# A hybrid two-layer model on one core: the rows of the routed experts are picked on chip by one-hot matmuls instead of through DRAM

**Profile.** How to read it: one execution, slowest core, us unless ns; L and a number is a source line. 1 busy time by engine, 2 the same in 40 slices (tenths; PEclk the granted TensorE clock), 3 DMA queues, 4 the chain that set the end, 5 groups by cost and what they waited for, 6 DMA issues and landing times. The chain is left out here.

```text
span 2626.7 us, 43611 instructions
## 1 busy us (share of the span) xinstructions
PE 2123.4 (81%) x16471; PEld 1406.4 (54%) x16471; DVE 722.0 (27%) x1857; ACT 503.3 (19%) x1115; POOL 147.9 (6%) x174
## 2 busy tenths in 40 slices
PE   5999999995984777777777889999757777777767
PEld 4466666665434555555554455544445555555543
DVE  1555555553013111111112235540221111111122
ACT  3233333331111000000003323330200000000031
POOL 1111111111001000000001000000010000000010
PEclk8999999995997767777677999999966677677779
DMA  3733323322506999999984111113369999999831
GB/s 84 103 72 88 85 87 93 94 46 70 197 23 248 385 384 379 378 388 390 388 325 159 49 43 30 30 57 154 129 251 374 380 383 385 384 379 377 319 136 40
DMA packets 213675, 549.17 MB, mean 209 GB/s; under 512 B 69968, under 2 KB 149712, under 8 KB 196848
## 3 DMA queue, kind: packets, MB, share of 16 engines
q1 hardware_dynamic: 184240, 514.64, 55.5%
q10 hardware_dynamic: 24768, 16.94, 2.1%
q0 software_dynamic: 4608, 16.78, 1.7%
HBM read 502.51 MB, written 45.78 MB: 209 GB/s over the span
## 5 line engine op out<-in xcount | busy, mean ns | idle before, releaser
L480 PEld LDWEIGHTS bank<-w_ring,xT 128*32 128x32 f32 x8064 | 355.1, 159 | 72.9 <-issue 53.4
L480 PE MATMUL bank<-w_ring,xT 128*32 128x128 f32 x8064 | 387.3, 372 | 1.2 <-DVE xT L523 1.2
L1632 PE MATMUL bank<-hT,w_ring 128*128 128x512 f32 x768 | 343.6, 598 | 0.0
L464 PE MATMUL bank<-ident,big 32*128 32x32 f32 x256 | 85.1, 415 | 283.2 <-DMA big<-rows_in 283.2
L498 PE MATMUL bank<-w_ring,hTe 128*32 128x256 f32 x2016 | 230.4, 603 | 39.9 <-DVE hTe L537 39.9
L464 PEld LDWEIGHTS bank<-ident,big 32*128 32x128 f32 x256 | 70.0, 320 | 321.2 <-DMA big<-rows_in 257.2
L1286 PE MATMUL bank<-w_ring,big 128*128 128x512 f32 x512 | 224.1, 601 | 6.9 <-PEq L1555 5.9
L1632 PEld LDWEIGHTS bank<-hT,w_ring 128*128 128x128 f32 x768 | 142.9, 192 | 160.6 <-issue 159.9
L527 DVE TENSOR_TENSOR um<-bank,half 128x128 f32<-128x128 f32 x128 | 37.3, 291 | 614.9 <-ACT sg L554 614.9
L558 ACT ACTIVATE y<-bank 128x256 f32<-128x256 f32 x128 | 49.1, 383 | 712.4 <-PE bank L498 705.2
L1286 PEld LDWEIGHTS bank<-w_ring,big 128*128 128x128 f32 x512 | 98.5, 193 | 132.5 <-issue 132.5
(11 more groups left out here) (303 smaller groups left out, 2423.3 us busy)
## 6 DMA issues: line engine op xcount, KB each, us to landing
w_ring<-in_moe_w_gate_up SPq DMA_DIRECT2D x127, 2048.0 KB, 20.0
w_ring<-in_moe_w_down SPq DMA_DIRECT2D x127, 1024.0 KB, 22.1
big<-rows_in SPq DMA_DIRECT2D x129, 128.0 KB, 22.1
rows_out<-y ACTq DMA_DIRECT2D x516, 32.0 KB, 6.6
w_ring<-in_gdn_w_in SPq DMA_DIRECT2D x16, 1024.0 KB, 6.7
rows_in<-rank SPq DMA_DIRECT2D x8, 1536.0 KB, 10.0
w_ring<-in_gdn_w_in SPq DMA_DIRECT2D x16, 512.0 KB, 4.8
w_ring<-in_ple_w_gate SPq DMA_DIRECT2D x2, 4096.0 KB, 12.9
```

The source lines that it names most:

```text
L464: pe.matmul(g.bank[j][:, 0:SLOTS], m.xs[i][:, 0::KD], g.ident[0:SLOTS, 0:SLOTS], start=True, stop=True)
L480: last = pe.matmul(g.bank[2 + j][32 * q:32 * q + 32, 0:P].rearrange("p (h c) -> p h c", h=2), m.xT[j][:, k, :], w[:, q], start=k == 0, sto ...
L1632: last = pe.matmul(g.bank[PROJ[tile]][:, :], weights(tile)[:, k, :], g.hT[:, k, :], start=k == 0, stop=k == KD - 1)
```

**Timings so far.**

- time before, median of 3: 2616.61 us (2613.53 to 2617.29)
- the profiled execution: 2628.38 us, its span 2626.7 us
- busy TensorE matmul, weight load: 2123.4 us (81%), 1406.4 us (54%)
- busy VectorE, ScalarE, GpSimd: 722.0 us (27%), 503.3 us (19%), 147.9 us (6%)
- mean granted TensorE clock: 0.831 of full speed
- expert stages, TensorE at work: about 838 to 1390 us and 1935 to 2518 us

**Reference program.**

```python
h = rms_norm(x, norm_ffn_g[i])                    # 512 x 1024
p_group = softmax(ht @ w_router_group)            # 8 groups, the best one is taken
p_exp = softmax(e_logits[the group])              # 8 experts in it, the best two are taken
expert_idx = g_idx * 8 + e_local                  # 512 x 2
expert_w = g_prob * e_prob
xd = zeros(n_rows, d).at[dest].set(ht[tok_sorted])        # rows sorted by expert
for each block xb of an expert e:
    gu = xb @ w_gate_up[e]                        # 1024 x 512
    out = (silu(gu[:, :256]) * gu[:, 256:]) @ w_down[e]   # 256 x 1024
x = x + segment_sum(out[dest] * w_sorted, tok_sorted)
```

**Change tried.**

`rows_in`, its zeroing, the scatter and the reads back are gone. For each pass of four experts (128 slots) VectorE builds a table `sel` of 4 x 128 columns on each partition (`select`): a column is 1 where the token's slot number, for one of its two experts, is that slot. TensorE multiplies each 128-column part of the normalized rows by this table, summed over the four token tiles (`dispatch`), which gives the turned rows of four experts at a time; VectorE multiplies them by the gain into `xT` in two halves (`turned`). The matmuls for the next pass lie between those of the present one, for three, three and two of the eight parts behind the first, second and third expert. The overflow blocks are picked in the same way, 32 slots at a time, inside their own stage. The core of the diff:

```diff
 def zero_rows(sp, m, n):
 
 
-    rows = m.xd[bass.ds(ZERO_ROWS * n, ZERO_ROWS), :]
-    sp.dma_start(rows.rearrange("(p r) (a c) -> p (r a) c", p=P, a=4),
-                 m.zeros.unsqueeze(1).to_broadcast([P, 4 * ZERO_ROWS // P, 256])).then_inc(m.rows_zeroed, 16)
     rows = m.yd[bass.ds(P * n + EXPERTS * SLOTS, P), :]
     sp.dma_start(rows.rearrange("p (a c) -> p a c", a=4),
                  m.zeros.unsqueeze(1).to_broadcast([P, 4, 256])).then_inc(m.rows_zeroed, 16)
...
     m.destf = sb("destf", [P, 2, T])
+    m.iota_s = g.iota_s
     m.dest = [sb(f"dest{k}_{t}", [P, 1], U32) for k in range(2) for t in range(T)]
     m.cmp = g.big[0:1, 4096:4096 + OVER * EXPERTS].rearrange("p (b e) -> p b e", b=OVER)
     m.tblf = sb("tblf", [1, OVER + 1])
     m.tbl = sb("tbl", [1, OVER + 1], I32)
-    m.xT = [sb(f"xT{i}", [P, KD, SLOTS]) for i in range(2)]
+    free = g.big[:, 4096:8192]
+    m.xT = [free[:, 1024 * i:1024 * (i + 1)].rearrange("p (k s) -> p k s", k=KD) for i in range(2)]
+    m.sel = free[:, 2048:2560].rearrange("p (t s) -> p t s", t=T)
+    m.sel1 = free[:, 2560:3072].rearrange("p (t s) -> p t s", t=T)
+    m.destq = sb("dest_now", [P, 2, T])
...
     m.dn = [g.w[:, i, GU:GU + DN].rearrange("p (i d) -> p i d", i=2) for i in range(NBUF)]
 
     m.gu.append(g.hT[:, :, :].rearrange("p k (a f) -> p (k a) f", f=2 * FF))
     m.dn.append(sb("last_down", [P, 2, D])[:, :, :])
 
-    m.xd = nc.dram_tensor("rows_in", [ROWS, D], F32, kind="Internal").ap()
     m.yd = nc.dram_tensor("rows_out", [ROWS, D], F32, kind="Internal").ap()
...
@@ -394,8 +393,11 @@
             for k in range(2):
                 done(dve.tensor_tensor(m.tmp[:, :, :], m.rank[:, :, :], m.oh[k][:, :, :], ALU.mult))
                 done(dve.tensor_reduce(m.destf[:, k, :], m.tmp[:, :, :], AX, ALU.add))
+            done(dve.tensor_copy(m.destq[:, :, :], m.destf[:, :, :]))
+            for k in range(2):
                 for t in range(T):
-                    dve.tensor_copy(m.dest[k * T + t][:, :], m.destf[:, k, t:t + 1]).then_inc(rows, 1)
+                    count[0] += 1
+                    dve.tensor_copy(m.dest[k * T + t][:, :], m.destf[:, k, t:t + 1]).then_inc(vs, 1)
 
             done(dve.tensor_tensor(m.cmp[:, :, :], cs[0:1, :].unsqueeze(1).to_broadcast([1, OVER, EXPERTS]),
                                    g.iota_b[0:1, :].unsqueeze(2).to_broadcast([1, OVER, EXPERTS]), ALU.is_le))
@@ -403,13 +405,22 @@
             done(dve.tensor_scalar(m.tbl[:, 0:OVER], m.tblf[:, 0:OVER], EXPERTS - 1.0, None, ALU.min))
             done(dve.tensor_scalar(m.tbl[:, OVER:OVER + 1], cs[0:1, EXPERTS - 1:EXPERTS], 0.0, None, ALU.max))
 
-        @block.gpsimd
-        def _(pool):
-            for i in range(2 * T):
-                pool.wait_ge(rows, i + 1)
-                pool.indirect_dma_start(m.xd, bass.IndirectOffsetOnAxis(ap=m.dest[i][:, 0:1], axis=0),
-                                        g.xn[:, i % T, :], None).then_inc(sent, 16)
-            pool.wait_ge(sent, 16 * 2 * T)
+
+def select(dve, m, slots, step, count, free=None):
+
+
+    iota = m.iota_s[:, 0:slots].unsqueeze(1).to_broadcast([P, T, slots])
+
+    def of(k):
+        return m.destq[:, k, :].unsqueeze(2).to_broadcast([P, T, slots])
+    if free:
+        dve.wait_ge(*free)
+    dve.tensor_tensor(m.sel[:, :, 0:slots], iota, of(0), ALU.is_equal).then_inc(step, 1)
+    dve.tensor_tensor(m.sel1[:, :, 0:slots], iota, of(1), ALU.is_equal).then_inc(step, 1)
+    dve.wait_ge(step, count + 2)
+    dve.tensor_tensor(m.sel[:, :, 0:slots], m.sel[:, :, 0:slots], m.sel1[:, :, 0:slots], ALU.add).then_inc(step, 1)
+    dve.tensor_scalar(m.destq[:, :, :], m.destq[:, :, :], -float(slots), None, ALU.add).then_inc(step, 1)
+    dve.wait_ge(step, count + 4)
 
 
...
+    def is_int(v, n):
+        return isinstance(v, int) and v == n
 
     with nc.Block() as block:
         @block.sync
         def _(sp):
-            for i in range(NBUF):
-                sp.dma_start(m.xs[i], m.xd[SLOTS * i:SLOTS * (i + 1), :]).then_inc(xs_in[i], 16)
-
             def load_turn(it, weights=NBUF):
-                for i in range(NBUF):
+                for i in range(weights):
                     last = NBUF * (it - 1) + i + 1
-                    if i < weights:
-                        sp.wait_ge(S["gu"], last)
-                        load_expert(sp, m, a, layer, i, NBUF * it + i, loaded[i], (S["dn"], last))
-                    else:
-                        sp.wait_ge(S["dn"], last)
-                    sp.dma_start(m.xs[i], m.xd[bass.ds(SLOTS * (NBUF * it + i), SLOTS), :]).then_inc(xs_in[i], 16)
+                    sp.wait_ge(S["gu"], last)
+                    load_expert(sp, m, a, layer, i, NBUF * it + i, loaded[i], (S["dn"], last))
 
             with sp.Fori(1, PASSES - 1) as it:
                 load_turn(it)
...
-                return NBUF if i == NBUF - 1 and isinstance(it, int) and it == PASSES - 1 else i
-
-            def rows(it, i):
-                j = i % 2
-                pe.wait_ge(xs_in[i], 16 * (it + 1))
-                if not (isinstance(it, int) and it == 0 and i < 2):
-                    pe.wait_ge(S["xT"], NBUF * it + i - 1)
-
-                pe.matmul(g.bank[j][:, 0:SLOTS], m.xs[i][:, 0::KD], g.ident[0:SLOTS, 0:SLOTS], start=True, stop=True)
-                for k in range(1, KD):
-                    last = pe.transpose(g.bank[j][:, SLOTS * k:SLOTS * (k + 1)], m.xs[i][:, k::KD],
-                                        g.ident[0:SLOTS, 0:SLOTS])
-                last.then_inc(S["xt"], 1)
-
-            def gate_up(it, i):
+                return NBUF if i == NBUF - 1 and is_int(it, PASSES - 1) else i
+
+            def dispatch(it, ks):
+
+
+                if 0 in ks:
+                    pe.wait_ge(S["sel"], 4 * it + 4)
+                for k in ks:
+                    if k % 4 == 0 and not is_int(it, 0):
+                        pe.wait_ge(S["xT"], 2 * (it - 1) + k // 4 + 1)
+                    for t in range(T):
+                        last = pe.matmul(g.bank[k // 4][:, P * (k % 4):P * (k % 4 + 1)], g.xn[:, t, k::KD], m.sel[:, t, :],
+                                         start=t == 0, stop=t == T - 1)
+                    if k % 4 == 3:
+                        last.then_inc(S["xt"], 1)
+
+            def gate_up(it, side, i):
                 j, buf = i % 2, buffer(it, i)
                 pe.wait_ge(loaded[buf], 32 if buf == NBUF else 32 * (it + 1))
-                pe.wait_ge(S["xT"], NBUF * it + i + 1)
-                if not (isinstance(it, int) and it == 0 and i < 2):
+                if i == 0:
+                    pe.wait_ge(S["xT"], 2 * it + 2)
+                if not (is_int(it, 0) and i < 2):
                     pe.wait_ge(S["um"], NBUF * it + i - 1)
                     pe.wait_ge(S["sg"], NBUF * it + i - 1)
                 for k in range(KD):
                     w = m.gu[buf][:, k, :].rearrange("p (h q c) -> p q h c", h=2, q=4)
                     for q in range(4):
                         last = pe.matmul(g.bank[2 + j][32 * q:32 * q + 32, 0:P].rearrange("p (h c) -> p h c", h=2),
-                                         m.xT[j][:, k, :], w[:, q], start=k == 0, stop=k == KD - 1)
+                                         m.xT[side][:, k, SLOTS * i:SLOTS * (i + 1)], w[:, q], start=k == 0, stop=k == KD - 1)
                 last.then_inc(S["gu"], 1)
 
...
@@ -499,29 +508,41 @@
                                          m.dn[j][:, n, 256 * q:256 * (q + 1)], start=n == 0, stop=n == 1)
                 last.then_inc(S["dn"], 1)
 
-            def turn(it):
+            def turn(it, side):
                 for i in range(NBUF):
-                    rows(it, i)
-                    if not (isinstance(it, int) and it == 0 and i == 0):
+                    gate_up(it, side, i)
+                    if not (is_int(it, 0) and i == 0):
                         down(it, i)
-                    gate_up(it, i)
-
-            turn(0)
-            with pe.Fori(1, PASSES - 1) as it:
-                turn(it)
-            turn(PASSES - 1)
+                    if not is_int(it, PASSES - 1):
+                        dispatch(it + 1, ((0, 1, 2), (3, 4, 5), (6, 7), ())[i])
+
+            dispatch(0, range(KD))
+            turn(0, 0)
+            turn(1, 1)
+            with pe.Fori(1, PASSES // 2 - 1) as h:
+                turn(2 * h, 0)
+                turn(2 * h + 1, 1)
+            turn(PASSES - 2, 0)
+            turn(PASSES - 1, 1)
             down(PASSES, 0)
 
-        def vector_turn(dve, it):
-            first = isinstance(it, int) and it == 0
+        def vector_turn(dve, it, side):
+            def turned(it, side, h):
+
+                dve.wait_ge(S["xt"], 2 * it + h + 1)
+                if not is_int(it, 0) and not is_int(it, 1):
+                    dve.wait_ge(S["gu"], NBUF * (it - 1))
+                dve.tensor_tensor(m.xT[side][:, 4 * h:4 * (h + 1), :], g.bank[h][:, :].rearrange("p (k s) -> p k s", k=4),
```

(65 more changed lines are left out.)

**After the run.** New time over old: 1.0329, so slower.

The kernel became slower: 2701.45 us (median of 4 runs, 2694.45 to 2705.97) against 2615.07 us (2611.89 to 2617.29) of the kernel before on the same chip. The ratio is 1.0329, with a 95% interval of 1.0303 to 1.0354. The profiled execution spans 2699.1 us.

What follows compares the result with a forecast made beforehand. The prediction took the DMA engines to stay the bound in the expert stages: -43 (row reads) + 6 (stage starts) + 10 (overflow block) - 2 (zeroing) = -29 us, forecast 2588 us, range 2568 to 2630.

Steps and rivals of the forecast that it cites:

- The DMA engines are the bound: Expert stages: DMA engines, busy throughout at 384 GB/s, set the pace before the change and stay the bound after it.
- A row read is worth its bytes, 0.34 us for an expert: Expert stages: without the rows in, an expert falls from 8.87 to 8.53 us, 43 us less for 128 experts.
- The dispatch costs TensorE 3.0 us for an expert: Expert stages: 64 instructions for four experts at 0.19 us each, about 3.0 us an expert, replacing 1.6 us of turning.
- VectorE has room: Expert stages: VectorE can take its added work; no time was put on it.
- The clock rises as TensorE idles less: Expert stages: TensorE's clock should rise from 0.70 towards the 1.00 of the dense stretch.
- TensorE needs 8.1 us for an expert, just below the DMA engines' 8.53: Expert stages: TensorE's 6.6 us an expert becomes about 8.1 at clock 0.70, under the DMA engines' 8.53 us.
- The start and the overflow block: Stage starts: about 3 us worse in each layer, 6 us; layer 1's overflow block: about 10 us more.
- What the zeroing is worth: Delta stage: taking the zeroing out gives at most 2 us.
- The strongest way to the other side, about 2680 us: Dispatch loads and matmuls don't hide each other, clock stays 0.70: TensorE bounds at about 9.3 us an expert; slower: chance 0.16.

**Why the prediction was wrong.**

The main cause of the measured outcome: TensorE, not the DMA engines, came to set the pace of the expert stages. A pass of four experts takes it 37.8 us, while the DMA engines would need 30.9. It spends 16.0 of the 37.8 us on the dispatch and waits 4.4 us for VectorE's `turned`. With the new matmuls' weights taken from adjacent columns (the same count and shapes, but other features than the gate/up weights belong to, so a wrong result) the kernel took 2459.22 us, and with VectorE's turning and slot table moved ahead of its wait for the fourth expert, and nothing else, 2566.38 us, against 2701.45 us with the change as it stands and 2615 us before it. Either one is enough to turn a loss of 3.3% into a gain, the second into one of 1.85% (interval of the ratio 0.9764 to 0.9867). The first of these kernels also had no overflow block, some 27 us; the expert stage of layer 0 alone took 481.7 and 516.2 us against 586.6 us after and 552.5 us before.

Point by point:

- **"The DMA engines are the bound" before: right.** They were full at 384 GB/s, and putting the row reads back onto a variant with adjacent weights and the earlier turning brought the rate from 424 back to 384 GB/s and the stage from 482.5 to 546.2 us. That they'd stay the bound after the change is what failed: the dispatch's price and the wait for VectorE, below, put TensorE's pass above theirs.
- **A row read is worth its bytes, 0.34 us for an expert: a term mis-sized, on the favourable side.** Put back alone with their zeroing, the 128 KB reads cost 1.14 us by the rates and 1.0 us by the length of the stage. Without them the rate is 424 GB/s, and the floor of an expert is 7.73 us and not 8.53. The gain at stake was 133 us as measured (128 x 1.14 = 146 by the rates) and not 43.
- **The dispatch costs TensorE 3.0 us for an expert: the step that failed first.** It costs 16.0 / 4 = 4.0 us. The price of 0.19 us for an instruction was taken from the transposes of the norm stage, which read the same tile with the same step. The dispatch instructions take 0.25 us, at full clock too, and with adjacent weights 0.12 at full clock. The trace of before had the better comparison: in the overflow block 16 instructions of real matmuls with the same step of 32 bytes took 4.00 us, 0.25 each. The prediction quotes these 4 us but calls them transposes. In the expert stage a matmul's strided load took 320 ns, that of a transpose of the same tile 226 ns (busy us, mean ns of one):

```profile
L605 PEld LDWEIGHTS bank<-ident,big 32*128 32x128 f32 x16 | 3.9, 329 | 5.6 <-issue 5.6
L466 PEld LDWEIGHTS bank<-ident,big 32*128 32x128 f32 x896 | 132.8, 226 | 0.0
L464 PEld LDWEIGHTS bank<-ident,big 32*128 32x128 f32 x256 | 70.0, 320 | 321.2 <-DMA big<-rows_in 257.2 <-issue 64.1
```

So here transposes were no measure for matmuls with the same step. Why a transpose's load is shorter no run shows.

- **"VectorE has room": the step that failed with it.** It is idle for most of the stage, but busy shares don't show order. The last half of the rows is turned behind the fourth expert's `h2`, and that waits for ScalarE, which is issuing stores. This costs TensorE 4.4 us in each pass, and 2.6 us more because it runs at the lower clock after it. With the turning and the table moved ahead, 135 us went, though a wait of about 2 us in each pass stayed. This could be read from the diff: the four lines of `turned` and `select` stand after two waits that they don't need.
- **The clock rises as TensorE idles less: right.** It rose from 0.70 to 0.88 and, without the wait, to 0.95.
- **TensorE needs 8.1 us for an expert, just below the DMA engines' 8.53: the total was right by luck, the comparison wrong.** TensorE was busy for 8.0 us, since the higher clock took off about what the dearer dispatch put on. But an expert took it 9.45 us: the sum counted busy time alone and put the waits at nothing, and they are 1.5 us, 1.1 of them for `turned`. A wait for `hTe` of 0.3 us in each expert was there before the change too.
- **The start and the overflow block: right in kind.** The start of a stage costs about 4 us (3 were said), the overflow block 13 us (10 were said). What the zeroing is worth doesn't show: the transposes ahead of layer 0's routing start at 786.83 us before and 782.58 after, but between 774.0 and 784.4 in six variants; two variants measured on one occasion came to them at 774.5 us with the zeroing and at 774.0 without it.
- **The strongest way to the other side, about 2680 us: it is what happened, for half of its reason.** Its 9.3 us of TensorE for an expert match the measured 586.6 / 63 = 9.31. It had loads and matmuls that don't hide each other, which is near to the slow strided load, though with adjacent columns the same instructions took half as long. It also had the clock staying at 0.70, which it didn't; the wait for VectorE took that place. It was given a chance of 0.16, too little for a sum that left 8.1 us of work in 8.53 us, with a borrowed price for its largest term.

**What to carry to other kernels.**

When work moves from the DMA engines to TensorE, price the new matmuls from instructions of the same kind whose stationary operand has the same step in memory, not from transposes. Busy time is not the time that a pass takes: add the waits of the engine's own chain before comparing it with the other bound, above all when the two lie as near as 8.1 and 8.53 us. Look in each engine's program order for what stands ahead of the operation that the critical engine will wait for: an idle engine can still be late by a chain of waits. Small transfers in a full DMA queue can cost more than their bytes, here three times as much, so what their removal is worth has to be measured with them out, not taken from the mean rate with them in.

**What the runs showed of the hardware.**

- A float32 matmul with 128 x 128 weights and 128 moving columns took 0.50 us for its two instructions when the weights' columns lay 32 bytes apart, 0.258 us at 8 bytes and 0.245 us when adjacent; the mean weight load took 334, 212 and 208 ns. The Trainium skill (SBUF — State Buffer, the note on cachelines in the section Door 1: The DMA port swizzle) says that SBUF has 16-byte lines, and that reads reach full bandwidth only with at least two accesses to a line. The three measured steps agree with that: adjacent float32 columns put four elements in such a line, a step of 8 bytes two, a step of 32 bytes one. The transposes of the norm stage don't fit it so simply: with the same step of 32 bytes their loads took 212 ns on the mean.
- At the step of 32 bytes the pace depended neither on the moving columns nor on the clock: 64 instructions with 128 moving columns took 15.54 us at a granted clock of 0.87, and 64 with 32 moving columns 15.42 us at 0.50, the lower level of 1.2 GHz. At a step of 8 bytes it did change with the clock: 24 instructions took 3.09 us at full clock and 3.86 us at 0.78.
- 128 KB reads into 32 partitions in a full queue cost 1.0 to 1.14 us each, 115 GB/s by the latter; without them the DMA engines moved 424 GB/s. The Trainium skill (SBUF — State Buffer, Door 1: The DMA port swizzle) says that 32 partitions reach only 8 of the 16 ports between the DMA engines and SBUF. By its figure for them, 218 GB/s, the estimate would be 0.6 us; the run shows nearly twice that, so the ports would be at most a part of it, and what the rest is wasn't tried.
- The issue of four stores held ScalarE's queue for 1.76 us at the end of one pass and 2.13 us one expert earlier, during which the activation behind them, whose operand was ready, didn't start.
